# The first out-projection of a two-block layer as three fp32r products of split operands

## What was changed

The out-projection becomes three fp32r products per `k`. ScalarE writes the upper parts of the four 1 MB places of `w_out` and of the mixed heads; GpSimd subtracts the lower parts of three of the places and of the attention's heads, VectorE those of the fourth place and of the delta rule's heads. The copies and subtractions stand between the steps of the recurrence. ScalarE's load of `ctx_2` and the squares of it keep their place behind the last step of the recurrence and ahead of the turned heads, but now stand behind the splits. On SyncE, four expert places move ahead of the wait for `delta_out_done`; one of the other first places and `cw_ka` move behind the out-projection.

```diff
 # TensorE
-            def project(units, m, k0, k1):
+            def project(m, k0, k1):
                 half, b = divmod(m, 2)
                 for k in range(k0, k1):
-                    mm = pe.matmul(out_banks[m][:], mixT[:, k, b * P:(b + 1) * P], units[k // 4][:, k % 4, :],
-                                   start=(k == 0), stop=(k == KD - 1))
+                    w = out_unit(2 * half + k // 4)
+                    rows_ = mix_upper[k // 4][:, k % 4, b * P:(b + 1) * P], mix_lower[:, k, b * P:(b + 1) * P]
+                    mm = split_product(out_banks[m][:], rows_, [w_[:, k % 4, :] for w_ in w], k == 0, k == KD - 1)
...
+            pe.wait_ge(out_lower_done, 2)
+            project(0, 0, 4)
+            project(1, 0, 4)
             pe.wait_ge(delta_out_done, 1)
...
+            pe.wait_ge(out_lower_done, 3)
+            project(2, 0, 4)
+            pe.wait_ge(in1_lower_done, OUT_AT + 3)
+            project(0, 4, KD)
+            project(1, 4, KD)
+            pe.wait_ge(out_lower_done, 4)
+            project(2, 4, KD)
...
 # SyncE
             stream(NPRE - 4, NPRE)
+            for n in range(4):
+                ring_place_free(n)
+                load_expert_unit(sp, n, 0)
             sp.wait_ge(delta_out_done, 1)
             load_expert_unit(sp, 8, 0)
             load_expert_unit(sp, 11, 0)
-            sp.dma_start(cw_ka, w_in2[:, 512:768].rearrange("(k p) n -> p k n", p=P)).then_inc(ctx_a_landed, 16)
...
-            for n in range(4):
-                ring_place_free(n)
-                load_expert_unit(sp, n, 0)
-            sp.wait_ge(v_ready, at["delta"])
-            sp.wait_ge(delta_out_done, 1)
-            load_first_place(sp, 5)
...
+            sp.wait_ge(squares_done, 4)
             load_first_place(sp, 4)
             for n in first_places:
                 ring_place_free(n)
                 load_expert_unit(sp, n, EPG)
+            sp.wait_ge(out_sum_ready, 2 * NB)
+            load_first_place(sp, 5)
+            sp.dma_start(cw_ka, w_in2[:, 512:768].rearrange("(k p) n -> p k n", p=P)).then_inc(ctx_a_landed, 16)
 # ScalarE
+            def upper_out(n):
+                u_ = NPRE - 4 + n
+                act.wait_ge(unit_landed[u_ % NS], 16 * (u_ // NS + 1))
+                act.activation(out_upper[n][:], slot_of(u_), ACT.Copy).then_inc(in1_upper_done, 1)
+            act.activation(mix_upper[0][:], mixT[:, 0:4, :], ACT.Copy).then_inc(in1_upper_done, 1)
             x_mod(MOD_DELTA[0])
+            upper_out(0)
...
-            for n in MOD_DELTA[1:]:
-                x_mod(n)
+            x_mod(MOD_DELTA[1])
+            act.wait_ge(v_free, at["R"])
+            upper_out(2)
+            act.wait_ge(v_ready, at["QS"])
+            upper_out(1)
+            x_mod(MOD_DELTA[2])
+            act.wait_ge(v_ready, at["Y"])
+            upper_out(3)
             act.wait_ge(v_ready, at["delta"])
             act.dma_start(hnc[:], v("ctx_2")...).then_inc(s_ctx, 16)
             act.wait_ge(s_ctx, 16)
-            for b in range(NB):
-                act.activation(sqc[:, b, :], hnc[:, b, :], ACT.Square, ...).then_inc(squares_done, 1)
+            act.wait_ge(v_ready, at["mod", MOD_LAST - 1])
+            for b in range(NB):
+                act.wait_ge(squares_done, NB + b)
+                act.activation(sqc, hnc[:, b, :], ACT.Square, ...).then_inc(squares_done, 1)
+            for hp in range(2):
+                bank = PSV[(at["heads turned"] + hp - 1) % 3]
+                act.wait_ge(v_ready, at["heads turned"] + hp)
+                act.activation(mix_upper[1][:, 2 * hp:2 * hp + 2, :], bank[:]..., ACT.Copy,
+                               scale=vc[:, ROWS["gdn"]:ROWS["gdn"] + 1]).then_inc(in1_upper_done, 1)
 # VectorE
             link(vec.tensor_tensor(ov, ov, z..., ALU.mult))
+            dve.wait_ge(in1_upper_done, OUT_AT + 4)
+            vec.tensor_tensor(ring_lower[:, (NPRE - 3) % NS, :], slot_of(NPRE - 3), out_upper[1][:],
+                              ALU.subtract).then_inc(in1_lower_done, 1)
             dve.wait_ge(power_done, nrs)
             vec.tensor_tensor(ov, ov, spread(rsg, P), ALU.mult).then_inc(delta_out_done, 1)
...
-                vec.tensor_scalar(mixT[:, 4 + 2 * hp:6 + 2 * hp, :], bank[:]...,
-                                  vc[:, ROWS["gdn"]:ROWS["gdn"] + 1], None, ALU.mult).then_inc(v_free, 1)
+                dve.wait_ge(in1_upper_done, OUT_AT + 6 + hp)
+                vec.scalar_tensor_tensor(mix_lower[:, 4 + 2 * hp:6 + 2 * hp, :], bank[:]...,
+                                         vc[:, ROWS["gdn"]:ROWS["gdn"] + 1], mix_upper[1][:, 2 * hp:2 * hp + 2, :],
+                                         ALU.mult, ALU.subtract).then_inc(in1_lower_done, 1)
 # GpSimd
+            def lower_out(n, uppers):
+                pool.wait_ge(in1_upper_done, OUT_AT + uppers)
+                pl.tensor_tensor(ring_lower[:, (NPRE - 4 + n) % NS, :], slot_of(NPRE - 4 + n), out_upper[n][:],
+                                 ALU.subtract).then_inc(out_lower_done, 1)
+            pool.wait_ge(in1_upper_done, OUT_AT + 1)
+            pl.tensor_tensor(mix_lower[:, 0:4, :], mixT[:, 0:4, :], mix_upper[0][:], ALU.subtract).then_inc(out_lower_done, 1)
+            lower_out(0, 2)
+            lower_out(2, 3)
             power(rsg)
+            lower_out(3, 5)
             power(rs5[:, 0:2])
```

More of the change, by code:

```diff
@@ L173, in two_blocks @@
                        ("in1_upper3", 16424, [P, SLOT]), ("row_parts", 18984, [P, 2, KD, T]),
-                       ("in1_upper1", 23088, [P, SLOT]), ("gate_parts", 25136, [P, 2, KD, 8]))):
+                       ("in1_upper1", 23088, [P, SLOT]), ("gate_parts", 25136, [P, 2, KD, 8])),
+                      (("out_upper1", 8192, [P, SLOT]), ("out_upper2", 10240, [P, SLOT]), ("out_upper3", 14376, [P, SLOT]),
+                       ("mix_upper1", 17952, [P, 4, T]), ("out_upper0", 20008, [P, SLOT]), ("mix_lower", 22312, [P, 8, T]),
+                       ("mix_upper0", 25760, [P, 4, T]))):
             end = 0
@@ L185, in two_blocks @@
         row_parts, in1_upper = parts["row_parts"], [parts[f"in1_upper{n}"] for n in range(5)]
+        out_upper, mix_lower = [parts[f"out_upper{n}"] for n in range(4)], parts["mix_lower"]
+        mix_upper = [parts[f"mix_upper{n}"] for n in range(2)]
         token_parts, in2_upper = parts["token_parts"], [parts[f"in2_upper{n}"] for n in range(4)]
@@ L225, in two_blocks @@
         mS, mE, mP = ar(20004, 2, 384), ar(20772, 2, 384), ar(21540, 2, 384)
-        mixT = ar(22308, 8, T)
-        mp = ar(24356, 2, 512)
+        mixT = ar(22312, 8, T)
+        mp = ar(24360, 2, 512)
         rows = ar(25636, P)
@@ L240, in two_blocks @@
         rt = ar(18944, 1024)
-        sqc, sqx = ar(8192, NB, D), ar(22180, NB, D)
+        sqc, sqx = ar(24360, D), ar(22180, NB, D)
         hnc, hTc = ar(12288, NB, D), ar(22176, KD, T)
@@ L311, in two_blocks @@
         heads_paired = sem("heads_paired")
+        out_lower_done = sem("out_lower_done")
         scores2_done, exps2_done, turned2_done, probs2_copied, heads_squared = map(sem, ("scores2_done", "exps2_done", "turned2_done", "probs2_copied", "heads_squared"))
@@ L414, in two_blocks, with out_unit @@
         out_banks = (PSA[0], PSA[1], PSA[2], PSX[0])
+        OUT_AT = in1_count(len(IN1) - 1)
+        def out_unit(n):
+            return [v.rearrange("p (k n) -> p k n", k=4) for v in (out_upper[n][:], ring_lower[:, (NPRE - 4 + n) % NS, :])]
         def mview(n):
@@ L884, in _ @@
             mm.then_inc(v_ready, 1)
-            ks_at = nv
+            ks_at = at["R"] = nv
+            at["QS"] = nv + 1
             bank = v_bank()
@@ L916, in _ @@
             pe.wait_ge(a_free, na)
[L917 to L920, removed]
+            nu += 4
+            pe.wait_ge(out_lower_done, 2)
+            project(0, 0, 4)
+            project(1, 0, 4)
             pe.wait_ge(delta_out_done, 1)
+            at["heads turned"] = nv + 1
             for hp in range(2):
@@ L945, in _ @@
                 turn_pair(xres, kp, v_bank()).then_inc(v_ready, 1)
-            project(out_units[1], 3, 0, KD)
+            project(3, 0, KD)
             pe.wait_ge(v_free, nv)
@@ L1430, in _ @@
             stream(NPRE - 4, NPRE)
-            sp.wait_ge(delta_out_done, 1)
-            load_expert_unit(sp, 8, 0)
-            load_expert_unit(sp, 11, 0)
-            sp.dma_start(cw_ka, w_in2[:, 512:768].rearrange("(k p) n -> p k n", p=P)).then_inc(ctx_a_landed, 16)
-            def ctx_columns(c0):
-                return w_in2[:, bass.ds(c0, CTX_W)].rearrange("(k p) n -> p k n", p=P)
             def ring_place_free(n):
@@ L1445, in _, with ctx_columns @@
                 load_expert_unit(sp, n, 0)
-            sp.wait_ge(v_ready, at["delta"])
             sp.wait_ge(delta_out_done, 1)
-            load_first_place(sp, 5)
+            load_expert_unit(sp, 8, 0)
+            load_expert_unit(sp, 11, 0)
+            def ctx_columns(c0):
```

(31 more changed lines are left out.)

## The computation

```python
def first_block(x, ...):
    ...
    y_a = moba_attention(mq, mk, mv)            # 256 x 512
    ...
    o_b = gated_delta_rule(gq, gk, gv, log_decay, beta)
    o_b = rmsnorm(o_b, gdn_norm[l]) * jax.nn.silu(gz)
    y_b = o_b.reshape(B, S, GDN_WIDTH)          # 256 x 512
    mix = jnp.concatenate([y_a, y_b], axis=-1)  # 256 x 1024
    x = x + jnp.einsum('bse,ed->bsd', mix, w_out[l])   # w_out: 1024 x 1024, the product that changes
    h = rmsnorm(x, ffn_norm[l])
    y = hierarchical_moe(h, w_group[l], w_router[l], w_gate[l], w_up[l], w_down[l])  # 32 experts
    x = x + y
    return rmsnorm(x, final_norm)

def reference(...):
    return second_block(first_block(x, ...), c_2, ctx_2, ...)
```

## The kernel as it stood

| | before |
|---|---|
| median of 3 runs | 795.76 us (793.94 to 797.08) |
| profiled execution: time, span | 796.86 us, 795.1 us |
| granted TensorE clock, mean of the span | 0.989 |
| TensorE busy | 742.2 us (93%) |
| VectorE, ScalarE, GpSimd busy | 443.9, 321.3, 44.0 us |
| DMA share (GB/s) in 167.0:174.5, 174.5:186.0, 186.0:198.0 us | 0.94 (363), 0.45 (144), 1.05 (414) |
| ScalarE copy to an upper part, 128x2048 | 1910 ns |
| VectorE subtraction to a lower part, 128x2048 | 2288 ns |
| load of `ctx_2` (1 MB), from issue to landing | 6.0 us |

### One profiled run, no edit

One profiled execution on the slowest core, in us unless ns is written; L12 is line 12 of the kernel. 1 busy time (PEld: TensorE's weight loads), 2 busy tenths in 40 slices (PEclk: granted clock), 3 DMA queues, 4 the chain that ended last, 5 costly groups with the idle time before them and its releaser, 6 DMA issues. The chain is left out here.

```text
span 795.1 us, 13968 instructions
## 1 busy us (share of the span) xinstructions
PE 742.2 (93%) x5673; PEld 539.8 (68%) x5673; DVE 443.9 (56%) x772; ACT 321.3 (40%) x554; POOL 44.0 (6%) x39
## 2 busy tenths in 40 slices
PE   8999999899989999887876899999999999999998
PEld 5979976564646656544544587666548788888886
DVE  3899765544642331230330589688385865776665
ACT  4666433411432340340340664588432434343431
POOL 1000021001000000000000032301100000000000
PEclk9999999999999999998999999999999999999999
DMA  8894449988989999999999996610025445664201
GB/s 279 294 368 160 159 156 405 333 338 313 418 327 415 410 418 418 414 418 415 420 420 410 399 281 231 219 40 2 1 106 212 160 159 185 224 221 165 106 1 54
DMA packets 106387, 208.17 MB, mean 262 GB/s; under 512 B 7861, under 2 KB 55254, under 8 KB 98526
## 3 DMA queue, kind: packets, MB, share of 16 engines
q1 hardware_dynamic: 105406, 205.19, 68.8%
q10 hardware_dynamic: 864, 2.18, 0.8%
q0 software_dynamic: 64, 0.05, 0.0%
HBM read 206.31 MB, written 1.08 MB: 261 GB/s over the span
## 5 line engine op out<-in xcount | busy, mean ns | idle before, releaser
L2654 DVE TENSOR_TENSOR unit_parts<-ring,unit_parts 128x2048 fp32r<-128x2048 f32 x33 | 75.5, 2289 | 58.9 <-ACT unit_parts L1964 58.9
L1964 ACT ACTIVATE unit_parts<-ring 128x2048 fp32r<-128x2048 f32 x33 | 62.9, 1912 | 73.9 <-PE psa L1323 43.0
L1038 PE MATMUL psv<-ring,arena 128*32 128x256 f32 x960 | 60.9, 410 | 15.4 <-DMA ring<-in_w_up_dram 13.1
L1322 PE MATMUL psv<-column_parts,unit_parts 128*128 128x512 f32 (+1 forms) x192 | 65.5, 389 | 1.6 <-DVE arena L2742 1.4
L1322 PE MATMUL psa<-column_parts,unit_parts 128*128 128x512 f32 (+1 forms) x192 | 65.1, 388 | 0.0
L1038 PEld LDWEIGHTS psv<-ring,arena 128*32 128x32 f32 x960 | 34.2, 118 | 37.4 <-issue 22.6
L1323 PE MATMUL psv<-column_parts,unit_parts 128*128 128x256 f32 (+1 forms) x192 | 52.0, 271 | 0.0
L1323 PE MATMUL psa<-column_parts,unit_parts 128*128 128x256 f32 (+1 forms) x192 | 52.0, 271 | 0.0
L2785 POOL TENSOR_TENSOR small<-small,consts 128x2 f32<-128x2 f32 (+4 forms) x15 | 28.2, 1884 | 381.8 <-DVE small L2488 239.8
L1770 ACT ACTIVATE arena<-psv 128x256 f32<-128x256 f32 x8 | 3.1, 383 | 100.1 <-PE psv L1038 100.1
L1322 PEld LDWEIGHTS psv<-column_parts,unit_parts 128*128 128x128 f32 x192 | 36.1, 188 | 9.3 <-DVE unit_parts L2654 1.5
(11 more groups left out here) (441 smaller groups left out, 1688.7 us busy)
## 6 DMA issues: line engine op xcount, KB each, us to landing
ring<-in_w_gate_dram SPq DMA_DIRECT2D x43, 1024.0 KB, 9.3
ring<-in_w_up_dram SPq DMA_DIRECT2D x39, 1024.0 KB, 5.1
arena<-in_w_down_dram SPq DMA_DIRECT2D x32, 1024.0 KB
ring<-in_w_mod_dram SPq DMA_DIRECT2D x24, 1024.0 KB, 7.8
ring<-in_w_in_dram SPq DMA_DIRECT2D x23, 1024.0 KB, 10.0
ring<-in_w_down_dram SPq DMA_DIRECT2D x11, 1024.0 KB, 7.2
ring<-in_w_out_dram SPq DMA_DIRECT2D x8, 1024.0 KB, 8.0
arena<-in_w_in_dram SPq DMA_DIRECT2D x8, 512.0 KB, 16.3
```

Source lines behind the costliest of these rows:

```text
L1038: mm = pe.matmul(mG[32 * e:32 * e + 32, f0:f0 + FF], XT[:, k, 32 * e:32 * e + 32], w, start=(k == 0), stop=(k == KD - 1))
L1322: pe.matmul(both_parts(bank, t_0, t_1), hi, col_parts[:, :, k, t_0:t_1], start=(k == 0), stop=False)
L1964: act.activation(unit_parts[q % 3][:, 0, :], slot_of(NPRE + u_), ACT.Copy).then_inc(upper_done, 1)
L2654: vec.tensor_tensor(lo, slot_of(NPRE + at["mlp"] + 3 * n + kind), hi, ALU.subtract).then_inc(lower_done, 1)
```

## A guess before measuring

Bound by the chain from recurrence through norm, turned heads, out-projection and router to first expert pass; at most 4.3 us from cheaper products against later heads and ctx_2 sums to about zero: 795.3 us, range 791.8 to 799.0.

## On the chip

New time over old: 1.0089, so slower.

The changed kernel takes 802.87 us (median of four runs, 800.97 to 803.12) against 795.27 us for the kernel before in the same comparison: a ratio of 1.0089, 95% interval 1.0063 to 1.0115. It is slower by about 7 us. The profiled execution took 800.97 us, with a span of 798.8 us and a mean granted clock of 0.985.

What follows compares the result with a forecast made beforehand.

Steps and rivals of the forecast that it cites:

- the 24 on the path: Out-projection products after the wait for the recurrence's norm: each saves 0.18 us as three fp32r products, at most 4.3 us together.
- the first 8: Out-projection products that run in the wait for the recurrence's norm, which ends at 182.8 us: they give nothing.
- GpSimd needs about 5.1 us for a subtraction: 128x2048 subtraction on GpSimd, four times 1.28 us; two should just be done when the norm's power is due.
- The heads are turned 0.7 us later: VectorE's 2.29 us subtraction ahead of the norm's last multiply, partly in its 1.65 us wait for GpSimd, delays heads 0.7 us.
- The way named for a slower end: ctx_2 lands after 190 us and GpSimd takes twice its estimate beside VectorE, holding the power back: about 800.5 us; slower, chance 0.14.
- `ctx_2` lands at 185 to 187 us: Load issued some 3 us later into a full DMA, instead of landing at 181.4; TensorE resumes near 190.5 us, not 187.1.
- the forecast of no loss: Whole kernel: gains and new work sum to about zero, 795.3 us; chance 0.68 for the same time.
- the forecast 205.3: End of the out-projection, near 205.3 us, as before (205.2).
- If `ctx_2` lands early, 3 us are gained.: Faster case at the load of ctx_2 before the turned heads: 3 us gained; chance 0.18 for faster.

## Review

### Why the prediction was wrong

The main cause: two of GpSimd's subtractions of the lower parts of `w_out` (4.54 and 5.16 us) ran at the same moments as VectorE's square and last multiply of the recurrence's norm, and VectorE stood still meanwhile, which the prediction had put at nothing. The two operations took 4.53 and 5.53 us in place of 1.22 and 1.23, so the heads were turned 8.8 us later and the router started 6.8 us later; the kernel took 802.9 us in place of 795.3. With those two subtractions replaced by fills of zeros, and nothing else, both operations took 1.22 us again and the ratio to the kernel before fell from 1.0089 to 1.0045. What was left of the loss came from the late `ctx_2`: with its squares moved behind ScalarE's copies of the turned heads as well, the ratio was 0.9961.

The Trainium skill tells this in "SBUF — State Buffer", section "Who interferes with whom": a VectorE instruction with two SBUF inputs contends with a GpSimd instruction that reads SBUF, not with one that only writes it. The traces agree on both halves: 4.53 and 5.53 us beside a subtraction, 1.22 us beside fills that covered both operations almost wholly.

Point by point:

- *Three fp32r products take 0.68 us where a float32 product takes 0.86; the 24 on the path gain at most 4.3 us, the first 8 nothing.* Right in kind and nearly in size: 0.70 us measured. From the turned heads to the router TensorE gained only 2.0 us (20.4 in place of 22.4), since about 2 us went to the slower clock after its wait; with the fills and the moved squares, at a granted clock of 1.00, the stretch took 18.5 us, a gain of 3.9.
- *GpSimd needs about 5.1 us for a subtraction and is done with two when the norm's power is due.* Right in size (4.54 us), but in time only by luck: GpSimd was done at 180.11 us, and VectorE, held by it, asked for the power only near 182.7 us. At its usual pace VectorE would have asked near 179.4 us (the square begun at 176.67 us, and 2.7 us from there to the request, as in the kernel before). The estimate asked only whether GpSimd would be late, not what it would do to VectorE.
- *The heads are turned 0.7 us later, for VectorE's own extra subtraction.* This is the step that failed. The extra subtraction itself cost 0.6 us, as forecast, but the heads' delay was 8.8 us, and 7.6 of it are the two operations that stood still. Their times were taken from a trace in which GpSimd had no such work beside them. The way named for a slower end had GpSimd slowed beside VectorE; the loss came the other way round.
- *`ctx_2` lands at 185 to 187 us, and its squares then hold the heads until TensorE resumes near 190.5 us.* The mechanism was there, but mis-sized: the load was issued 0.8 us later and not 3 (176.17 against 175.33 us), yet took 12.6 us to land in place of 6.0, and its first square began at 188.8 us. In the changed kernel it stood behind VectorE: with the squares moved behind the heads' copies alone the ratio was 1.0064, not clearly different from 1.0089. It is the second limit, and by itself it would have undone the forecast of no loss: with the fills alone VectorE waited 5.56 us for ScalarE, TensorE resumed at 193.18 us and not 190.5, ran its next 4.5 us at a granted clock of 0.50, which the prediction left out, and came to the router at 210.21 us in place of the forecast 205.3; the ratio was 1.0045.
- *If `ctx_2` lands early, 3 us are gained.* With fills and the squares behind the copies, the kernel took 794.36 us, a ratio of 0.9961, and the router started 3.2 us before that of the kernel before. That is what the cheaper products are worth once neither limit stands; but this run leaves two lower parts out of the result, and a version that computes all was not measured.

The early expert loads cut both ways. Put back (with the fills in place), `ctx_2` took 4.9 us to land in place of 11.5 with the fills alone (12.6 in the changed kernel), but the first expert pass then waited 3.1 us for a later place, and the ratio was 1.0047.

### What to carry to other kernels

Before work goes to an idle GpSimd, look at what VectorE does in those microseconds: here two operations with both inputs in SBUF did not run beside a GpSimd subtraction, and each cost the chain nearly the whole rest of it (3.3 and 4.3 us). The sign is a row several times its usual length that ends about one usual duration after another engine's end (1.09 and 1.08 us here, for a usual 1.22). Where two delays reach the same consumer, taking one away shows little; take away each and both before either is called harmless.

### What was not expected of the hardware

- The blocking seems to go both ways, by order of start: in the changed kernel GpSimd's later subtraction, begun at 185.32 us while VectorE's own subtraction (both inputs in SBUF) ran until 186.11 us, took 5.16 us in place of 4.54. With the squares moved it was the same: 5.15 us, where the one before it took 4.56. No run was made for this alone.
- GpSimd's small power (128x8, 2.60 us from 182.74 us) also reads SBUF, yet VectorE's subtraction that began within it took its usual 2.29 us. So not every span of GpSimd in which it reads SBUF holds VectorE; whether any part of this one would was not measured.
- TensorE's wait had a price of its own. The granted clock of the changed kernel by stretch (us, busy time of PE, PEld, DVE, ACT, POOL, then PEclk, DMA share, GB/s):

```profile
186.00:191.60 5.60, 0.08 (x1) 0.00 (x0) 5.60 (x3) 2.30 (x4) 4.47 (x1) 0.76 0.13 50
191.60:196.00 4.40, 4.39 (x15) 3.87 (x16) 2.54 (x7) 1.37 (x2) 0.32 (x1) 0.54 0.73 248
196.00:206.00 10.00, 10.00 (x46) 8.08 (x46) 2.79 (x4) 0.00 (x0) 0.38 (x1) 1.00 0.71 265
```

After 5.5 idle us most of the next stretch ran at the lower level of 1.2 GHz: the turned heads took 1.97 us (1.04 before), and products started every 0.43 us in place of 0.23. With the fills alone, 4.34 idle us were followed by 4.5 us at 0.50.
